# Gating every other batch of dense tokens on ScalarE's one-hot rows in a two-layer SSD / pooling / expert kernel

**Profile.** How to read it: one execution, slowest core, us unless ns; L and a number is a source line. 1 busy time by engine, 2 the same in 40 slices (tenths; PEclk the granted TensorE clock), 3 DMA queues, 4 the chain that set the end, 5 groups by cost and what they waited for, 6 DMA issues and landing times.

```text
span 3439.6 us, 36880 instructions
## 1 busy us (share of the span) xinstructions
PE 3191.1 (93%) x12568; PEld 2134.3 (62%) x12568; DVE 2697.7 (78%) x5061; ACT 955.6 (28%) x2074; POOL 1419.1 (41%) x1341
## 2 busy tenths in 40 slices
PE   7999999979999989999898897899989999899896
PEld 2555555544788878766664333688878866666342
DVE  2688888860799989997898656499989998799666
ACT  3243333430121137300462002121117500165000
POOL 1233333320123365447656652022354446655664
PEclk9999999989999989999999998999999999999998
DMA  5232222331558899999999996457899899999997
GB/s 219 74 104 98 101 101 99 119 119 74 210 185 304 298 380 326 352 375 392 387 353 380 409 408 233 161 201 268 297 357 329 318 383 381 409 349 354 409 409 306
DMA packets 246715, 948.74 MB, mean 276 GB/s; under 512 B 28288, under 2 KB 28416, under 8 KB 241280
## 3 DMA queue, kind: packets, MB, share of 16 engines
q0 software_dynamic: 147456, 536.94, 41.5%
q1 hardware_dynamic: 97056, 387.43, 30.3%
q10 hardware_dynamic: 2016, 22.02, 1.7%
HBM read 939.99 MB, written 6.29 MB: 275 GB/s over the span
## 4 chain that ended last, share of the span: by engine, by line
PE 62%; DVE 19%; DMA 11%; issue 5%; ACT 2%; POOL 1%; SPq 0%; DVEq 0%; ACTq 0%; POOLq 0%
PE psum L916 31%; PE psum L1211 18%; PE psum L1228 6%; DMA v_ring<-in_v,ids 4%; PE psum L1146 3%; DVE w_blk L1310 3%; DMA v_blk<-in_v 3%; DMA u_blk<-in_ut 2%; DVE y_acc L1313 2%; DVE mod_row L1724 2%; DVE w_blk L1313 2%; DVE cv_c L1313 1%; DVE w_blk L1405 1%; DMA mod_row<-in_u,ids 1%; PE psum L1022 1%
## 5 line engine op out<-in xcount | busy, mean ns | idle before, releaser
L551 POOL DMA_INDIRECT mod_row<-in_u,ids x512 | 624.3, 1219 | 1201.1 <-DVE dots L1724 804.1
L1211 PE MATMUL psum<-v_blk,w_blk 128*128 128x512 f32 x2048 | 932.6, 606 | 53.3 <-DMA v_blk<-in_v 46.8
L916 PE MATMUL psum<-h_d,u_blk 128*128 128x256 f32 x4096 | 931.3, 386 | 22.3 <-DMA u_blk<-in_ut 21.1
L916 PEld LDWEIGHTS psum<-h_d,u_blk 128*128 128x128 f32 x4096 | 787.3, 194 | 166.1 <-DMA u_blk<-in_ut 31.3
L1313 DVE SCALAR_TENSOR_TENSOR y_acc<-v_ring,wts,y_acc 128x1024 f32<-128x1024 f32 x508 | 653.5, 1286 | 167.4 <-DMA v_ring<-in_v,ids 161.3
L1724 DVE CUSTOM_DVE_ANT_0 mod_row<-mod_row,h_row 128x1024 f32<-128x1024 f32 x512 | 624.8, 1223 | 117.7 <-DMA mod_row<-in_u,ids 112.9
L1211 PEld LDWEIGHTS psum<-v_blk,w_blk 128*128 128x128 f32 x2048 | 384.6, 193 | 512.9 <-issue 399.2
L559 POOL DMA_INDIRECT v_ring<-in_v,ids x512 | 584.9, 1142 | 263.9 <-issue 146.7
L916 PE MATMUL psum<-h_t,w_blk 128*128 128x512 f32 (+3 forms) x1184 | 445.7, 534 | 5.2 <-ACT h_t L635 5.2
L837 ACT ACTIVATE o<-iota,tab_t 128x128 f32<-128x128 f32 x1024 | 313.0, 388 | 209.7 <-PE psum L1228 209.7
L916 PEld LDWEIGHTS psum<-h_t,w_blk 128*128 128x128 f32 (+1 forms) x1184 | 225.3, 193 | 198.4 <-issue 187.4
(11 more groups left out here) (228 smaller groups left out, 2968.7 us busy)
## 6 DMA issues: line engine op xcount, KB each, us to landing
u_blk<-in_ut SPq DMA_DIRECT2D x256, 512.0 KB, 6.2
v_blk<-in_v SPq DMA_DIRECT2D x256, 512.0 KB, 6.8
w_blk<-in_mod_wt SPq DMA_DIRECT2D x80, 512.0 KB, 3.3
w_blk<-in_q_w SPq DMA_DIRECT2D x12, 2048.0 KB, 8.8
w_blk<-in_xbc_w ACTq DMA_DIRECT2D x7, 2048.0 KB, 9.4
w_blk<-in_mod_w SPq DMA_DIRECT2D x4, 2048.0 KB, 18.3
w_blk<-in_out_w SPq DMA_DIRECT2D x4, 2048.0 KB, 7.8
mod_row<-in_u,ids POOLq DMA_INDIRECT x512, 7.7
```

The source lines that it names most:

```text
L551: pool.indirect_dma_start(u_buf[k % RING], None, a["u"], bass.IndirectOffsetOnAxis(ids[:, i:i + 1], 0)).then_inc(u_full[k % RING], 16)
L916: ins = mm(dst, lhs(j), rhs(j), start=(j == 0), stop=(j == k - 1))
L1211: ins = mm(psum[:, 4 + 2 * t + h, :], w_blk[:, V_SLOTS[i], t * P:(t + 1) * P], v_blk[:, k % DRING, h * 512:(h + 1) * 512], start=(i == 0), ...
```

**Starting point.**

| | before |
|---|---|
| median of 3 runs | 3438.15 us (3428.98 to 3439.87) |
| profiled execution | 3441.38 us, span 3439.6 us |
| PE busy | 3191.1 us, 93% |
| DVE busy | 2697.7 us, 78% |
| ACT busy | 955.6 us, 28% |
| POOL busy | 1419.1 us, 41% |
| DMA | 948.74 MB, mean 276 GB/s |
| chain that ended last | PE 62%, DVE 19%, DMA 11%, issue 5%, ACT 2% |
| granted TensorE clock, mean | 0.962 |

**Computes.**

```python
def block(xb):
    q = (xb @ q_w).astype(jnp.float32).reshape(-1, PEER_HEADS, 2, PEER_HALF)
    s = jnp.einsum('thkc,hknc->thkn', q, keys.astype(jnp.float32))
    s1, i1 = lax.top_k(s[:, :, 0], PEER_TOPK)
    s2, i2 = lax.top_k(s[:, :, 1], PEER_TOPK)
    ...
    idx = jnp.take_along_axis(cidx, pos, axis=-1)
    g = jax.nn.softmax(top, axis=-1).astype(xb.dtype)
    a = jax.nn.gelu(jnp.einsum('td,thkd->thk', xb, u[idx]))
    return jnp.einsum('thk,thkd->td', g * a, v[idx])
```

**Patch.** In batches with an even number VectorE writes only the one-hot row, without the gate. ScalarE puts the gate there instead: its Relu, until now one instruction over all eight rows with scale -1 and bias 1, becomes eight instructions, one for each token, with scale -gate and bias gate. A negated copy of the gates is made beside each of the two table copies. Odd batches stay as they were.

```diff
--- before.py
+++ after.py
@@ -824,6 +824,7 @@
 
                 def table_copy(d):
                     act.wait_ge(tab_ps, 2 * layer + d + 1)
+                    s_.mul(tab[:, d, 2, :], psum[:, 2 + d, 2 * P:3 * P], -1.0)
                     s_.copy(tab_t[:, :, d * P:(d + 1) * P],
                             psum[:, 2 + d, 0:3 * P].rearrange("p (c t) -> p c t", c=3)).then_inc(
                         tab_ev, n.post(tab_ev))
@@ -837,6 +838,13 @@
                         ins = s_.activation(o2[:, k % 2, j, :], iota[:, :], ACT.Abs, bias=tab_t[:, 1, tau:tau + 1],
                                             scale=-1.0)
                     link(ins)
+                    if i % 2 == 0:
+                        for j in range(BATCH):
+                            tau = BATCH * i + j
+                            ins = s_.activation(o2[:, k % 2, j, :], o2[:, k % 2, j, :], ACT.Relu,
+                                                bias=tab_t[:, 2, tau:tau + 1], scale=tab[:, tau // P, 2, tau % P:tau % P + 1])
+                        ins.then_inc(oh_act, n.post(oh_act))
+                        return
                     s_.activation(o2[:, k % 2, :, :], o2[:, k % 2, :, :], ACT.Relu, bias=ones[:, 0:1],
                                   scale=-1.0).then_inc(oh_act, n.post(oh_act))
 
@@ -1767,10 +1775,14 @@
                         if k >= 2:
                             dve.wait_ge(g_ps, k - 1)
                         now = slice(i * BATCH, (i + 1) * BATCH)
-                        link(tt(o1[k % 2], bc(tab_t[:, 0, now], HALF),
-                                rep(iota[:, part * HALF:(part + 1) * HALF], BATCH), ALU.is_equal))
-                        tt(o1[k % 2], o1[k % 2], bc(tab_t[:, 2, now], HALF), ALU.mult).then_inc(
-                            oh_dve, n.post(oh_dve))
+                        same = tt(o1[k % 2], bc(tab_t[:, 0, now], HALF),
+                                  rep(iota[:, part * HALF:(part + 1) * HALF], BATCH), ALU.is_equal)
+                        if i % 2 == 0:
+                            same.then_inc(oh_dve, n.post(oh_dve))
+                        else:
+                            link(same)
+                            tt(o1[k % 2], o1[k % 2], bc(tab_t[:, 2, now], HALF), ALU.mult).then_inc(
+                                oh_dve, n.post(oh_dve))
                         if i > 0:
                             evict(i - 1)
                         feed(1)
```

**Estimate beforehand.** VectorE was taken to bound the first gate stage, with TensorE the limit after the change. Savings of 2 x (5 + 0.7) = 11 us, cut to 9 us for transfers, gave 3429 us, range 3417 to 3441.

**Outcome.** About level: a run takes 0.23% less time than it did.

| | before | with the change |
|---|---|---|
| median | 3434.88 us (3428.98 to 3440.05, 14 runs) | 3428.53 us (3419.46 to 3431.64, 14 runs) |
| ratio | | 0.9977, 95% interval 0.9968 to 0.9986 |
| span of the profiled execution | 3439.6 us | 3426.5 us |
| VectorE busy | 2697.7 us | 2655.5 us |
| ScalarE busy | 955.6 us | 1079.6 us |

The account below looks back on a forecast made before the run.

Parts of the forecast that it names:

- within 0.3%: Whole kernel: time changes by no more than 0.3%, chance 0.47, beside faster by over 0.3% 0.42 and slower 0.11.
- sets the pace of the first gate stage: First gate stage: VectorE, busy 141.57 of 151.00 us, is the limit; the change takes 11 us from it per stage.
- what eight row-wise Relus cost: Even batches, first gate stage: eight Relus cost 2.45 us like the Abs, replacing one of 1.15; ScalarE gains 21 us.
- the new limit: First gate stage: VectorE falls to about 131 us, ScalarE rises to about 134, so TensorE at 143 us bounds it.
- The stage's new length: First gate stage of each layer: 146 us where 151 stood, 5 us saved per layer.
- hand-over waits: First gate stage: waits left by the tighter ScalarE, included in the expected 146 us beside TensorE's 143 us.
- The second gate stage: TensorE busy 170.40 of 184.00 us, VectorE 169.94; a ScalarE turn of 4.9 us still fits in TensorE's turn.
- The 0.7 us: Second gate stage, first batch: VectorE's mask, which TensorE waits for, comes about 0.7 us earlier per layer.
- The way to the other side: First gate stage: TensorE waits for ScalarE about 0.5 us in each of 32 heavy batches; then about 3447 us.

**Why the prediction was right in the time, and where it missed on the way.**

The prediction said 3429 us; 3428.53 was measured. That the two agree to 0.5 us is luck in part. The prediction took 9 us off a median of three runs, 3438.15 us; over 14 runs the kernel before took 3434.88 us, and the gain was 6.35 us. The range, 3417 to 3441 us, would also have held a change that does nothing; "within 0.3%" had the largest chance, 0.47, and came.

The prediction said that VectorE sets the pace of the first gate stage and that taking a 0.69 us pass from every second batch saves about 5 us there in each layer. The place was right. Before, this stage took 155.15 us on the mean of the four first stages in which no engine's work was changed (154.6 and 159.2 in one trace, 152.5 and 154.2 in another). With the change it took 151.4 us on the mean of four (151.2 and 151.6, and 151.0 and 151.8 with the change in the first stages only). That is 3.8 us a layer and 7.6 us in all, beside 6.35 us of measured time. With the gate left out of the even batches altogether, so that VectorE is relieved and ScalarE does what it did before, the stage took 146.5 us. With ScalarE's row-wise Relus added and VectorE's gate pass kept, it stayed at 155 us and the time at 3435 us. So the main cause of the gain is that VectorE's shorter turns hold TensorE up less in the first gate stages: the long waits, and most of the slow matmuls behind them, are gone. ScalarE takes back more than half of what this could give: 155.15 to 146.5 would be 8.6 us, of which 3.8 came.

How it came is something that the prediction's sum of busy times could not show. Of the 3.8 us, 2.4 are busy time of TensorE (146.5 to 144.1 us on the means of the same stages) with the same number of matmuls, which ran nearer to full clock, and only 1.4 are less waiting. In the trace pair TensorE waited as long in sum after as before, 6.5 and 6.6 us in layer 0 behind the first batches, but in waits of at most 0.85 us in place of 1.57.

**The step that failed: what eight row-wise Relus cost.** The prediction priced them as the row-wise Abs, 2.45 us, put ScalarE at about 134 us of work in the stage, and so made TensorE the new limit. They took 3.19 us, because each reads its scale as well as its bias from a tile: 479 ns each, against 386 ns with a constant scale. The rule is in the Trainium skill, "ScalarE: Activation LUTs", section "What ACT_TABLE_LOAD costs": each `[128,1]` pointer operand adds about 93 ns to an ACTIVATE. The traces agree, 479 - 386 = 93 ns. An even batch thus took ScalarE 5.56 us and not 4.9, two batches with the odd one 9.09 us. Eight batches with three evictions make 4 x 9.09 + 3 x 0.47 = 37.8 us, and the trace has 37.9 us from the gate matmuls at 1300.05 us to those eight batches later at 1337.93. TensorE alone does eight batches in 35.0 us, as the kernel without the long expert turns shows (1270.11 to 1305.12 us). ScalarE had no gap for 132 of the 151 us; its busy sum, 141.6 us beside TensorE's 143.4, hides this, as it makes two batches ahead of the stage and stands still at its start. TensorE was not the limit: it waited for ScalarE, mostly 0.5 to 0.7 us at a time. With a constant scale of -1, which gives the same rows, the stage fell to 146.5 us and the kernel took 3414.03 us.

**The stage's new length.** Predicted was a fall from 151 to 146 us, counted from 1263 us on; cut at the stage's own events the trace pair shows 154.6 to 151.2 and 159.2 to 151.6. The predicted 5 us lie between the two falls by luck: the relief was worth more than the 5 us that the prediction gave it (8.6), and ScalarE took back 4.9 us where the prediction had left only a little for hand-over waits.

**What the prediction did not see: TensorE's clock.** In one batch of eight in this stage VectorE does two expert steps. TensorE then waited up to 1.58 us for its mask, and behind many of these waits the granted clock fell, to 0.66 of full speed over 10 us in one of them: 16 gate matmuls took 2.94 us instead of 1.97 and the block behind them 6.09 instead of 3.67, 3.4 us beside the wait itself. With the extra expert steps moved out of the stage, and nothing else changed, the stage took 142.0 us; the kernel took 3424.01 us, since the steps cost 7 us per layer further on. The change shortens the long turn, and these waits fell to 0.85 us. Where ScalarE sets the pace, a fall of the clock costs little: the stage with the change took 151.8 us where there were three of them behind the first batch, 151.6 with one and 151.0 to 151.2 with none (the first batch, slow in the others, was at full clock in the one with three).

**The second gate stage.** Predicted was that both engines have room there and only the first batch comes 0.7 us earlier. Its length stayed at 168 to 169 us with and without the change: the room was there. The 0.7 us is not shown. The stretch ahead of this stage became 0.4 and 0.7 us shorter in the trace pair, but it was as short (265.3 and 264.95 us, against 265.0 and 266.1 before) where VectorE kept its gate pass. With the change in the second stages only the kernel took 3430.99 us, 5.7 us less than the kernel before beside it, ratio 0.9989 with an interval up to 1.0000; with the change in the first stages only it took 3429.56 us. So the times alone do not say that the gain comes from the first stages; the lengths of the stages do. Whether a microsecond or two come from the second ones is open.

**The way to the other side.** The prediction named TensorE's waits for ScalarE, 0.5 us in each heavy batch, as the way to 3447 us. Its sum does not close: 32 such waits are 16 us, and neither 3429 + 16 nor 3438 + 16 is 3447. The waits came, eleven of 0.25 to 0.85 us in the first stage of layer 0, but on odd batches too, and they replaced the waits for VectorE instead of adding to them.

**Left open.** The two kernels with 146.5 us stages (the gate left out, and the constant scale) were 23 to 24 us faster than the kernel before, with intervals from about 18 to 31 us; their two stages account for 17 us by the mean of 155.15 us. That mean rests on four stages from 152.5 to 159.2 us, and the two kernels were run four times each, so the rest may be spread; it was not tried. Nor was it settled when the clock falls. Three kernels had waits of 1.57 or 1.58 us: the kernel before, the one with only ScalarE's work added, and the one with the change in the second stages only. Of their twelve such waits eight were followed by slow matmuls. Of sixteen waits of 0.78 to 0.85 us in the two kernels with 146.5 us stages none was, but some of 0.56 to 0.60 us in other kernels were. So a shorter wait is not safe as such.

**What to carry to other kernels.**

Where several engines hand a ring round, write down each one's turn in instructions of their real form before moving work: an engine with much idle time can become the pacer, as ScalarE did which was busy 113 of 155 us in this stage. Count the operands that an instruction reads from tiles, and look for a form that needs one fewer. And look at the longest turn of an engine, not only at its mean: taking one expert step in eight batches out of this stage made it 13 us shorter, taking a pass out of every second batch 8.6 us, though each took about 10 us of work from VectorE. A step moved is not a step saved, though: half of the 13 us came back in the stretch behind. And compare TensorE's busy time for the same matmuls: when it falls, part of the gain is clock and not waiting.

**What the runs showed of the hardware that was not expected.**

- A 128x128 activation took 386 ns with one per-partition operand and 479 ns with two; eight in a row took 2.45 and 3.19 us, so the second operand costs in a stream too.
- TensorE's clock could fall from 2.4 GHz towards 1.2 GHz behind a wait as short as 1.57 us in the middle of a stretch in which it was otherwise nearly full (granted clock 1.00 before it, 0.66 on the mean of the 10 us behind it, 1.00 after them), and sometimes behind one of 0.60 us (2.75 us for 16 matmuls instead of 2.00).
- The first gate stage without such falls behind its first batch, with VectorE relieved and ScalarE's turn short, repeated to 0.1 us (146.46 to 146.52 us in four cases); with them the same stage, its work unchanged, ran from 152.5 to 159.2 us.
